# Preparing the next token tile three chunks earlier in an expert loop, with three token buffers

### What is the reference?

```python
def _swiglu(h, wg, wu, wd):
    return (jax.nn.silu(h @ wg) * (h @ wu)) @ wd

def _moe_swiglu(h, router_w, wg, wu, wd):
    ...
    top_v, top_i = lax.top_k(logits, TOP_K)          # TOP_K = 2
    w = jax.nn.softmax(top_v, axis=-1)
    gates = ...                                       # (tokens, 8 experts)
    for e in range(N_EXPERTS):
        out = out + gates[:, e:e + 1] * _swiglu(t, wg[e], wu[e], wd[e])
```

### Which lines change?

The three engines that run `prep_h(t + 1)` now call it behind chunk 1 of tile t, where they called it behind chunk 4. `hTt` has three buffers of which tile t uses number t % 3. The order of jobs comes from a list, and GpSimd issues the addition of tile t one job later: after the down product of (t + 1, 0) and the gather of (t + 2, 0).

```diff
+def jobs():
+    return [(s - c // 3, c) for s in range(NT + 1) for c in (3, 4, 5, 0, 1, 2) if 0 <= s - c // 3 < NT]
...
 # TensorE
-    for jn in range(njob + 1):
-        if jn < njob:
-            t, c = jn // NCH, jn % NCH
...
+    for jn in range(njob):
+        t, c = jl[jn]
...
+                x = mm(ps[:, bg, i * TS:(i + 1) * TS], b_[...], K.hTt[t % 3][:, dc, :], dc == 0, dc == 7)
...
         if jn >= 1:
...
+            down(jn - 1)
+        if c == 1 and t + 1 < NT:
+            prep_h(t + 1)
+    down(njob - 1)
...
 # ScalarE
-            if t >= 2:
-                ac.wait_ge(S["mu"], (t - 2) * NCH + NCH - 1)
-            copy(K.hTt[t % 2][:, half * 4:half * 4 + 4, :],
+            if t >= 3:
+                ac.wait_ge(S["mu"], last_mu[t - 3])
+            copy(K.hTt[t % 3][:, half * 4:half * 4 + 4, :],
...
-        if c == 4 and t + 1 < NT:
+        if c == 1 and t + 1 < NT:
             prep_h(t + 1)
...
 # VectorE
-        if jn < njob and cch == 4 and t + 1 < NT:
-            prep_h(jn // NCH + 1)
+        if jn < njob and cch == 1 and t + 1 < NT:
+            prep_h(t + 1)
...
 # GpSimd
+    def add_out(t):
+        po.wait_ge(S["yt"], t)
+        po.wait_ge(S["oi"], t)
+        if t >= 1:
+            po.wait_ge(S["oadd"], t - 1)
+        p.indirect_dma_start(K.out_d[:, :], IOA(ap=K.oi[t % 2][:, 0:1], axis=0), K.yt[t % 2][:, 0, :], None, compute_op=ALU.add).then_inc(*S["oadd"].tick(t, by=16))
+
+    full = None
+    for t, c in jobs():
         po.wait_ge(S["md"], t, c)
         gather(t + 1, c)
+        if full is not None:
+            add_out(full)
+            full = None
         if c == NCH - 1:
-            po.wait_ge(S["yt"], t)
...
+            full = t
+    add_out(full)
...
-    K.hTt = [at(F + 16384 + 4096 * i, "hTt%d" % i, [128, 8, TS], BF16) for i in range(2)]
+    K.hTt = [at(F + 16384 + 2048 * i, "hTt%d" % i, [128, 8, TS], BF16) for i in range(3)]
```

More of the change, by code:

```diff
@@ L816, in prep_h, with down @@
             x.then_inc(*S["hp"].tick(t, half))
+    jl = jobs()
+    def down(jn):
+        t, c = jl[jn]
+        ncg = 4 if c < 5 else 2
+        b_, a_ = K.wb[c], K.aT[jn % 2]
+        o0 = 16 * ncg * 128
+        pe.wait_ge(S["ma"], jn)
+        if c == 0:
+            pe.wait_ge(S["hT"], t, 1)
+        for i in range(ncg):
+            for dh in range(2):
+                x = mm(ps[:, 4 + 2 * (t % 2) + dh, :], a_[:, i, :],
+                       b_[:, o0 + i * 1024 + dh * 512:o0 + i * 1024 + (dh + 1) * 512],
+                       c == 0 and i == 0, c == NCH - 1 and i == ncg - 1)
+        x.then_inc(*S["md"].tick(t, c))
@@ L818, in pe_program @@
     prep_h(0)
     pe.wait_ge(S["ra"], 1, 31)
-    njob = NT * NCH
-    for jn in range(njob + 1):
-        if jn < njob:
-            t, c = jn // NCH, jn % NCH
[L824 to L841, removed]
-        if jn >= 1:
[L843 to L855, removed]
-            if c == 4 and t + 1 < NT:
-                prep_h(t + 1)
@@ new lines, in pe_program @@
+    njob = len(jl)
+    for jn in range(njob):
+        t, c = jl[jn]
+        ncg = 4 if c < 5 else 2
+        nf = ncg * 128
+        b_ = K.wb[c]
+        bg, bu = (0, 1) if jn % 2 == 0 else (2, 3)
+        if c == 0:
+            pe.wait_ge(S["hT"], t, 1)
+        pe.wait_ge(S["wb%d" % c], t)
+        if jn >= 2:
+            pe.wait_ge(S["ma"], jn - 2)
+        for i in range(ncg):
+            for dc in range(8):
+                x = mm(ps[:, bg, i * TS:(i + 1) * TS], b_[:, dc * nf + i * 128:dc * nf + (i + 1) * 128], K.hTt[t % 3][:, dc, :], dc == 0, dc == 7)
+        x.then_inc(*S["mg"].tick(jn))
+        for i in range(ncg):
+            for dc in range(8):
+                o = 8 * nf + dc * nf + i * 128
+                x = mm(ps[:, bu, i * TS:(i + 1) * TS], b_[:, o:o + 128], K.hTt[t % 3][:, dc, :], dc == 0, dc == 7)
+        x.then_inc(*S["mu"].tick(jn))
+        if jn >= 1:
+            down(jn - 1)
+        if c == 1 and t + 1 < NT:
+            prep_h(t + 1)
@@ L1167, in act_program @@
     act(K.e2[:, :], K.e2[:, :], AF.Exp).then_inc(*S["act_step"].tick("e2x", 0))
+    jl = jobs()
+    last_mu = {t: jn for jn, (t, c) in enumerate(jl) if c == NCH - 1}
     def prep_h(t):
@@ L1179, in act_program @@
     prep_h(0)
-    for jn in range(NT * NCH):
-        t, c = jn // NCH, jn % NCH
+    for jn, (t, c) in enumerate(jl):
         w = TS * (4 if c < 5 else 2)
@@ L1762, in dve_program @@
     prep_h(0)
-    njob = NT * NCH
+    jl = jobs()
+    njob = len(jl)
     for jn in range(njob + 1):
         if jn < njob:
-            t, cch = jn // NCH, jn % NCH
+            t, cch = jl[jn]
             w = TS * (4 if cch < 5 else 2)
@@ L1770, in dve_program @@
             if jn >= 2:
-                ve.wait_ge(S["md"], (jn - 2) // NCH, (jn - 2) % NCH)
+                ve.wait_ge(S["md"], *jl[jn - 2])
             tt(K.aT[jn % 2][:, 0:w // TS, :].rearrange("p i t -> p (i t)"), K.sg[jn % 2][:, 0:w], ps[:, 1 if jn % 2 == 0 else 3, 0:w], ALU.mult).then_inc(*S["ma"].tick(jn))
-        if jn >= 1 and (jn - 1) % NCH == NCH - 1:
-            t = (jn - 1) // NCH
-            ve.wait_ge(S["md"], t, NCH - 1)
+        if jn >= 1 and jl[jn - 1][1] == NCH - 1:
+            t0 = jl[jn - 1][0]
+            ve.wait_ge(S["md"], t0, NCH - 1)
             ve.wait_ge(S["bca"], "m", 1)
-            if t >= 2:
-                ve.wait_ge(S["oadd"], t - 2)
+            if t0 >= 2:
+                ve.wait_ge(S["oadd"], t0 - 2)
             for dh in range(2):
-                i = stt(K.yt[t % 2][:, 0, dh * 512:(dh + 1) * 512], ps[:, 4 + 2 * (t % 2) + dh, :], K.gt[t % 2][:, 0, 3:4],
+                i = stt(K.yt[t0 % 2][:, 0, dh * 512:(dh + 1) * 512], ps[:, 4 + 2 * (t0 % 2) + dh, :], K.gt[t0 % 2][:, 0, 3:4],
                         K.mbc[:, dh * 512:(dh + 1) * 512], ALU.mult, ALU.mult)
-            i.then_inc(*S["yt"].tick(t))
-        if jn < njob and cch == 4 and t + 1 < NT:
-            prep_h(jn // NCH + 1)
+            i.then_inc(*S["yt"].tick(t0))
+        if jn < njob and cch == 1 and t + 1 < NT:
+            prep_h(t + 1)
 def pool_program(K):
```

### What did one profiled run look like?

How to read it: one execution, slowest core, us unless ns; L and a number is a source line. 1 busy time by engine, 2 the same in 40 slices (tenths; PEclk the granted TensorE clock), 3 DMA queues, 4 the chain that set the end, 5 groups by cost and what they waited for, 6 DMA issues and landing times.

```text
span 3471.6 us, 67502 instructions; the slowest of 8 cores (3437.2 to 3471.6 us)
## 1 busy us (share of the span) xinstructions
PE 3023.2 (87%) x25821; PEld 1825.0 (53%) x25821; DVE 1581.4 (46%) x2822; ACT 1328.4 (38%) x1877; POOL 535.1 (15%) x547
## 2 busy tenths in 40 slices
PE   3987888887799999888888888299899999999899
PEld 2553333332355554343333333278787877778787
DVE  1667677765444344668677755222222221222121
ACT  2564788883511111454888864111111111111111
POOL 0001010100000000001101003422222222222221
PEclk9899999998999999999999989599999999999999
DMA  9349999895289998735999992614853446263511
GB/s 219 51 91 113 109 109 108 93 111 91 37 120 148 153 141 132 96 62 89 107 107 108 112 122 108 257 50 115 320 187 84 130 126 181 70 229 83 172 26 23
DMA packets 232378, 415.60 MB, mean 120 GB/s; under 512 B 46752, under 2 KB 171424, under 8 KB 223776
## 3 DMA queue, kind: packets, MB, share of 16 engines
q0 software_dynamic: 199536, 343.87, 61.0%
q1 hardware_dynamic: 32528, 67.41, 6.0%
HBM read 1105.17 MB, written 187.20 MB: 372 GB/s over the span
## 4 chain that ended last, share of the span: by engine, by line
PE 62%; DMA 12%; DVE 9%; issue 8%; ACT 7%; POOL 1%; SPq 1%; DVEq 0%; ACTq 0%; POOLq 0%
PE psall L296 62%; DMA wb_s<-wsc,wix 6%; ACT pt L867 4%; DMA adab<-ada_w 2%; DVE rec L1592 2%; DMA xin<-x 2%; DVE t L1207 1%; DVE oe L1210 1%; POOL hs L1936 1%; DVE xT L1207 1%; ACT tsq L867 1%; ACT L867 1%; DVE kf L1210 1%; DMA mixd<-og 0%; SPq L2014 0%
## 5 line engine op out<-in xcount | busy, mean ns | idle before, releaser
L296 PE MATMUL psall<-hTt,wb_s 128*128 128x128 bf16 x13728 | 818.9, 221 | 49.8 <-DMA wb_s<-wsc,wix 48.8
L296 PEld LDWEIGHTS psall<-hTt,wb_s 128*128 128x128 bf16 x13728 | 797.4, 99 | 100.7 <-issue 59.8
L867 ACT ACTIVATE pt<-psall,rk 128x1024 bf16<-128x1024 f32 (+1 forms) x592 | 621.3, 1092 | 130.8 <-PE psall L296 128.6
L1199 DVE TENSOR_TENSOR aT<-sg,psall 128x512 bf16<-128x512 f32 x234 | 150.5, 643 | 912.4 <-PE psall L296 906.2
L867 ACT ACTIVATE sg<-psall 128x512 f32<-128x512 f32 x234 | 131.4, 562 | 921.1 <-PE psall L296 919.6
L296 PE MATMUL psall<-wb_s,aT 128*128 128x512 bf16 x1716 | 408.4, 379 | 0.0
L296 PE MATMUL psall<-pt,va 128*128 128x512 bf16 x1168 | 362.1, 388 | 53.1 <-DVE oe L1210 52.7
L296 PE MATMUL psall<-qf,kf 96*128 96x512 bf16 x1168 | 358.6, 387 | 21.2 <-ACT pt L867 15.8
L296 PE MATMUL psall<-hT,wr_s 128*128 128x512 bf16 (+1 forms) x1760 | 359.1, 364 | 10.4 <-ACT hT L867 10.0
L1948 POOL DMA_INDIRECT wb_s<-wsc,wix x195 | 194.5, 998 | 755.6 <-PE psall L296 697.0
L296 PEld LDWEIGHTS psall<-hT,wr_s 128*128 128x128 bf16 x1760 | 173.9, 99 | 185.6 <-issue 20.5
(11 more groups left out here) (261 smaller groups left out, 2895.5 us busy)
## 6 DMA issues: line engine op xcount, KB each, us to landing
wsc<-moe_w_gate POOLq DMA_DIRECT2D x40, 1024.0 KB, 34.4
wsc<-moe_w_up POOLq DMA_DIRECT2D x40, 1024.0 KB, 41.4
wsc<-moe_w_down POOLq DMA_DIRECT2D x40, 1024.0 KB, 50.2
wb_s<-wsc SPq DMA_DIRECT2D x5, 3072.0 KB, 14.2
adab<-ada_w POOLq DMA_DIRECT2D x8, 1536.0 KB, 40.6
hs<-zt SPq DMA_DIRECT2D x13, 780.0 KB, 17.8
hld_s<-hs SPq DMA_DIRECT2D x39, 260.0 KB, 3.3
xin<-x SPq DMA_DIRECT2D x16, 512.0 KB, 15.3
```

Of the source, the lines that this page charges most:

```text
L296: return nc.tensor.matmul(o, lhsT=w, rhs=x, start=start, stop=stop)
L867: return nc.scalar.activation(out=o, in_=x, func=f, scale=scale, bias=bias)
L1199: return v.tensor_tensor(out=o, in0=a, in1=b, op=op)
```

### How fast was the old version?

| what | before |
|---|---|
| time, median of 3 runs | 3466.05 us (3463.92 to 3714.89) |
| the profiled execution's own time | 3472.62 us |
| span of its slowest core | 3471.6 us |
| spans of all cores | 3437.2 to 3471.6 us |
| PE busy | 3023.2 us (87%) |
| DVE busy | 1581.4 us (46%) |
| ACT busy | 1328.4 us (38%) |
| POOL busy | 535.1 us (15%) |
| chain that ended last | PE 62%, DMA 12%, DVE 9%, issue 8%, ACT 7% |
| gate and up matmuls of the experts | 818.9 us busy, 49.8 us idle before them |
| down matmuls of the experts | 408.4 us busy, 0.0 us idle before them |

### What was predicted before the run?

TensorE was taken as the bound in the expert loop. Stalls of 69 us in undisturbed tiles and 105 us at changes of expert gave +174 us, taken as +160: 3626 us, range 3560 to 3690 us.

### Did it help?

The edit cost 7.3% of the run time.

The changed kernel took 3745.64 us (median of 4 executions, 3720.18 to 3904.11) where the kernel before took 3468.55 us (median of 4). Computed this way the ratio is 1.0727 (95% interval 1.07 to 1.0754), which is about 252 us more. The profiled execution, one of the two undisturbed ones, took 3720.18 us; the other took 3722.97 us.

A forecast was written before the change was run, and what follows sets the result against it.

The forecast's parts named there:

- the wait: At chunk 1 VectorE's preparation waits for the just-issued addition and holds back (t, 2)'s product: 11.4 us against TensorE's 8.4 us.
- the list of jobs gives the old order: In the expert loop's job order no weight gets more time, so no wait of TensorE is removed; the transposes only move.
- a tile away from a change of expert: TensorE stands still for about 3 us in each of some 23 undisturbed tiles: 69 us.
- a change of expert: Tiles before and after it: 6 and 12 us standing still, less 3 us of covered weight waits; seven times, 105 us.
- the sum: Stalls of TensorE in undisturbed tiles and at changes of expert in the expert loop add up to +174 us.
- The discount for overlap: Over the expert loop some stalls should overlap, so +160 us was taken in place of +174 us.
- The way to the other side: VectorE sees the landing much sooner; only changes of expert cost, some 3 us each: 3487 us; chance of within 2% 0.10.
- The queue: At a change of expert the addition queues behind gathers: 23 us from issue to landing.

### Why was the prediction right or wrong?

**The main cause.** The change asks for a result right after it has arranged for that result to come later. VectorE's preparation of the next tile must wait until the addition of the tile before the current one has landed, because it overwrites the row numbers that this transfer reads. Before the change this wait stood at chunk 4: VectorE waited for an addition 7 times, 11.6 us in all, and TensorE never for the product behind it. Now it stands at chunk 1, and the addition is issued one job later. TensorE waits 37 times for the product behind it, 208.3 us on core 1 (whose records are complete, as those of the slowest core 0 are not), and after nearly every wait it works at its lower clock for a while, which adds 53.2 us of busy time. With the changed kernel's preparation made to wait for an addition one tile older (a third buffer of gates and row numbers, everything else as changed) all 37 waits went, and the ratio to the kernel before fell from 1.0727 to 1.0083. With the addition issued early again as well it was 1.0008. With only VectorE's preparation put back behind chunk 4 the two fastest of four executions took 3480.66 and 3484.99 us.

**The direction and the wait were right.** The prediction was slower, with 0.88, for this wait: 3626 us, 160 us above the kernel before, with a range up to 3690 us. The measured difference was 252 us. It also saw that the list of jobs gives the old order, so that no weight wait could be removed by it; with the wait and the late addition both out, the kernel took the time of the one before, and no gain had been hidden.

**The waits were sized well.** For a tile away from a change of expert about 3 us were forecast, in 23 tiles, 69 us. Core 1 shows 23 waits of 2.2 to 3.4 us, 59.5 us. For a change of expert 6 and 12 us were forecast, less 3 us of weight waits, 105 us in all. Core 1 shows 14 waits of 8.8 to 16.3 us, 148.8 us, and the weight waits fell by 43.8 us: 105.0 us. This agreement is luck, as two errors cancelled: the waits were 21 us per change and not 18, and they cover 6 us of weight waits and not 3.

**The step that failed: the sum stopped at the waits.** It put the slower clock behind each wait at nothing, without a reason. Nearly each wait is followed by about 3 us in which TensorE works at the lower of its two levels: after a wait of 3.38 us the next 3.10 us had a granted clock of 0.54, where the matmuls before the wait and after the slow stretch had 1.00. TensorE's busy time in the expert stage of core 1 (the last 1230 us of its span before, 1449 us after) rose by 53.2 us for the same matmuls, 1.4 us for each of the 37 waits, net of what the weight waits that went had cost; on the other cores without gaps in their records it rose by 54 to 62 us. With the preparation behind chunk 2 (14 waits) core 1's busy time was 20.9 us above before, and with the addition put back alone (7 waits) 10.5 us, 1.5 us a wait in both; over the other cores the figure a wait goes from 0.8 to 2.3 us, so the size for one wait is rough. By core 1 a wait of 2.6 us costs about 4 us.

A sign of it was in the profile before, core 1, at a change of expert. The first line is a stretch: its length, busy us of TensorE, its weight loads, VectorE, ScalarE and GpSimd with instructions, then the granted clock, the DMA share and GB/s. The others are matmuls with start, length and, in brackets, the wait before them:

```profile
2600.00:2630.00 30.00, 24.57 (x306) 19.87 (x304) 4.67 (x15) 3.74 (x7) 3.95 (x4) 0.94 0.75 227
```

```profile
2606.82 5.36 PE L296 MATMUL psall<-hTt,wb_s 128*128 128x128 bf16 x64 [3.57 <-DMA wb_s<-wsc,wix]
...
2615.76 3.73 PE L296 MATMUL psall<-hTt,wb_s 128*128 128x128 bf16 x64 [1.86 <-DMA wb_s<-wsc,wix]
```

The same 64 matmuls took 5.36 us behind a wait of 3.57 us and 3.73 us behind one of 1.86 us.

The Trainium skill, TensorE: Matmul & The Clock Gate, section HAM oscillation — how this bites in real kernels, tells of a loop in which a DMA wait on every tile throttles the array anew each time, so that the transition is paid on every tile. The trace here agrees for 35 of the 37 waits of core 1, as with 0.54 after the wait of 3.38 us, although here it is VectorE's product and not a transfer that TensorE waits for.

**The discount for overlap failed too, and is smaller.** From the 174 us of waits the prediction took 14 us off for stalls that should overlap. All 37 waits stood on every core. The idle time of the stage rose by 165.8 us on core 1, where the short waits were also shorter than forecast, and by 173 to 180 us on the other cores without gaps in their records, which is about the sum before the discount.

**The rest of the difference.** 219.0 us are in the expert stage of core 1, and on the other cores it grew by 229 to 241 us. The slowest core of the profiled execution, core 0, also came to that stage 20 us later than the slowest core before it. The granted clock of cores 0 and 1 was 0.92 between 950 and 1300 us there, and 1.00 on core 2, in code that the change does not touch. Cores 2 to 7, which came to the stage in time, ended at 3677.1 to 3687.5 us, some 216 us above the slowest core before; in the other execution that the ratio rests on cores 0 to 3 ended at 3671.7 to 3684.8 us and cores 4 to 7 at 3702.9 to 3721.9 us. So some 35 us of the 252 us go with a lower clock of some of the cores in these two executions, and whether the change has a part in it was not tried. The 174 us of forecast waits, the 53 us of slower matmuls and the 20 us by which core 0 came late make 247 us, but the last could not be foreseen.

**The way to the other side did not happen.** It was that the landing is seen much sooner than the 6.4 us read from the trace before. VectorE was released 7.4 us after the issue in a tile with no change of expert near it, and there TensorE stood still for 3.38 us.

**The queue.** In the changed kernel, at a change, VectorE was released 12.8 us after the addition's issue at 2862.08, at 2874.91, with the DMA engines 100% busy, against 7.4 us in a tile where no weights moved. With only the addition put back at its old place, one issued ahead of the first gather of a change released VectorE after 6.8 us and caused no wait of TensorE, and the next, issued behind the rest of the gathers, after 23.4 us, with a wait of 13.87 us. The Trainium skill, DMA: Bandwidth & Descriptors, section Queues, rings and completion order, states for the queues of SyncE and ScalarE that each DMA engine consumes the descriptors of a ring in their order, and that the semaphore increment lands only after all of that engine's earlier writes. The additions here go by GpSimd's queue, and their times fit the same order: the bytes issued ahead count. That the gathers and the addition merely share the engines was not told apart from it.

### What carries over to other kernels?

When a stage is moved earlier, list every wait at its head and ask when the event behind each is issued, not only whether the data that the stage is for are there. If a transfer still reads a small tile, another buffer of that tile can free the stage cheaply: here 20 bytes per partition took the ratio from 1.0727 to 1.0083. Then ask whether the early stage gains anything at all; here it did not. Price a new wait of TensorE as the wait and the slow stretch behind it, and count the waits, not only their sum.

### What did the runs show of the hardware that was not expected?

The loss of clock came after waits as short as 2.2 to 3.4 us, and it grew little with their length. After the wait of 3.38 us it was 1.4 us (3.10 us at 0.54, so 46% of it). After a wait of 8.82 us the timeline of TensorE in the kernel after, core 1, shows:

```profile
2878.14 3.57 PE L301 MATMUL psall<-wb_s,aT 128*128 128x512 bf16 x8 [8.82 <-DVE aT L1211]
2881.51 4.29 PE L301 MATMUL psall<-hTt,wb_s 128*128 128x128 bf16 x64
2885.63 1.89 PE L301 MATMUL psall<-wb_s,aT 128*128 128x512 bf16 x8
```

The eight down matmuls took 3.57 us and, once the clock was back, 1.89; the gate and up took 4.29 us and not 3.74. That is a loss of 2.2 us after a wait 2.6 times as long.

Over all waits of that core, with the loss taken as the 9.3 us after each wait times one minus the granted clock, the 23 short ones (mean 2.6 us) lost 1.5 us each and the 14 long ones (mean 10.6 us) 2.0 us each. So many waits of 2 to 3 us cost more than few long ones of the same sum. Two of the short ones, of 2.17 and 2.73 us, lost nothing:

```profile
2386.37 1.89 PE L301 MATMUL psall<-wb_s,aT 128*128 128x512 bf16 x8 [2.73 <-DVE aT L1211]
```

In the kernel before, nine of the ten waits for weights of 1.1 to 1.9 us on core 1 lost less than 0.3 us.

An addition that released VectorE 7.4 us after its issue in a tile where no weights moved needed 12.8 us behind one gather, and VectorE waited up to 30.1 us for one that lay behind several.
